# The latent and query phase of an MLA mixer on eight cores: one pipeline by 512 tokens, and an output projection by token block

**Trace summary.** One profiled execution on the slowest core, in us unless ns is written; L12 is line 12 of the kernel. 1 busy time (PEld: TensorE's weight loads), 2 busy tenths in 40 slices (PEclk: granted clock), 3 DMA queues, 4 the chain that ended last, 5 costly groups with the idle time before them and its releaser, 6 DMA issues.

```text
span 6053.5 us, 79966 instructions; the slowest of 8 cores (6023.1 to 6053.5 us)
## 1 busy us (share of the span) xinstructions
PE 5501.3 (91%) x28920; PEld 2630.2 (43%) x29472; DVE 1760.9 (29%) x2648; ACT 1608.0 (27%) x2179; POOL 257.6 (4%) x666
## 2 busy tenths in 40 slices
PE   6999999998999999999999996599658978999798
PEld 2444444654654444444444442244224433444343
DVE  2122123444443122122122112343234422122212
ACT  2111111663562111111121102335233433111211
POOL 0000001001000000000000000000000000000000
PEclk9999999999999999999999998899789999999899
DMA  4245243234235254254243244311522143253432
GB/s 119 39 114 127 39 102 104 42 80 124 50 96 135 39 137 104 39 132 112 39 124 89 39 94 136 87 46 53 162 83 50 56 118 102 39 135 102 136 56 84
DMA packets 237454, 539.03 MB, mean 89 GB/s; under 512 B 19728, under 2 KB 19728, under 8 KB 237072
## 3 DMA queue, kind: packets, MB, share of 16 engines
q1 hardware_dynamic: 190560, 360.82, 18.5%
q0 software_dynamic: 46512, 173.07, 17.1%
HBM read 597.80 MB, written 109.05 MB: 117 GB/s over the span
## 4 chain that ended last, share of the span: by engine, by line
PE 84%; DVE 5%; ACT 4%; DMA 3%; issue 3%; SPq 1%; DVEq 0%; POOL 0%; ACTq 0%; POOLq 0%
PE ps L394 84%; DMA xn<-xs 2%; ACT arena L444 1%; DVE arena L512 1%; ACT arena L912 1%; DVE arena L1285 1%; SPq L406 1%; ACT arena L493 1%; DVE arena L462 1%; DMA xn<-xT 0%; DVE arena L1168 0%; DVE xn L704 0%; DVE rc L1284 0%; DMA outT<-xn 0%; DMA arena<-cosT 0%
## 5 line engine op out<-in xcount | busy, mean ns | idle before, releaser
L394 PE MATMUL ps<-arena,wbf 128*128 128x512 bf16 x19438 | 4357.3, 382 | 112.7 <-DVE arena L512 35.6
L394 PEld LDWEIGHTS ps<-arena,wbf 128*128 128x128 bf16 x19872 | 1939.3, 98 | 2440.8 <-issue 185.6
L572 DVE TENSOR_TENSOR arena<-sg,ps 128x512 bf16<-128x512 f32 x704 | 483.9, 687 | 1924.9 <-PE ps L394 1864.1
L570 ACT ACTIVATE sg<-ps 128x512 f32<-128x512 f32 x704 | 420.3, 597 | 1975.0 <-PE ps L394 1953.0
L394 PE MATMUL ps<-arena 128*128 128x512 bf16 (+6 forms) x3571 | 708.5, 330 | 52.2 <-ACT arena L912 23.8
L394 PE MATMUL ps<-arena,ones_sb 128*128 128x512 bf16 x567 | 191.9, 477 | 331.4 <-ACT arena L444 253.0
L394 PEld LDWEIGHTS ps<-arena 128*128 128x128 bf16 (+1 forms) x3680 | 295.8, 97 | 348.8 <-issue 201.7
L912 ACT ACTIVATE arena<-ps 128x1024 bf16<-128x1024 f32 (+1 forms) x448 | 304.7, 700 | 394.1 <-PE ps L394 387.1
L626 DVE SCALAR_TENSOR_TENSOR rr<-ps,rr 128x512 f32<-128x512 f32 x224 | 154.9, 691 | 758.0 <-PE ps L394 610.7
L1257 ACT ACTIVATE rr<-ps 128x1024 bf16<-128x1024 f32 (+1 forms) x320 | 284.7, 895 | 316.1 <-PE ps L394 313.2
L422 POOL DMA_DIRECT2D wbf<-wblob x314 | 166.4, 530 | 4367.9 <-PE ps L394 4283.7
(11 more groups left out here) (51 smaller groups left out, 1283.6 us busy)
## 6 DMA issues: line engine op xcount, KB each, us to landing
xn<-xs SPq DMA_DIRECT2D x56, 2048.0 KB, 12.3
wbf<-wblob POOLq DMA_DIRECT2D x206, 512.0 KB, 5.3
xs<-rr SPq DMA_DIRECT2D x236, 256.0 KB, 2.8
rr<-xs SPq DMA_DIRECT2D x172, 256.0 KB, 4.2
wbf<-wblob POOLq DMA_DIRECT2D x60, 704.0 KB, 7.0
xn<-xT SPq DMA_DIRECT2D x8, 2048.0 KB, 12.0
rr<-xT SPq DMA_DIRECT2D x64, 256.0 KB, 4.4
xn<-xs SPq DMA_DIRECT2D x64, 256.0 KB, 7.9
```

The source lines that it names most:

```text
L394: sch.add('pe', lambda e: e.matmul(out, lhsT, rhs, start=start, stop=stop, skip_group_check=skip), rd, wr)
L570: sch.add('act', lambda e: e.activation(sgt[:], pg[:], AF.Silu), [pgR], [sgR])
L572: sch.add('dve', lambda e: e.tensor_tensor(av, sgt[:], pu[:], ALU.mult), [sgR, puR], [st['act'][s][1]])
```

**Timings so far.**

| | before |
|---|---|
| time, median of 3 runs | 6052.37 us (6052.3 to 6057.59) |
| profiled execution, time | 6055.09 us |
| profiled execution, span of the slowest core (core 0) | 6053.5 us |
| spans of the 8 cores | 6023.1 to 6053.5 us |
| TensorE (PE) busy | 5501.3 us, 91% |
| VectorE (DVE) busy | 1760.9 us, 29% |
| ScalarE (ACT) busy | 1608.0 us, 27% |
| granted TensorE clock, mean of core 0 | 0.963 |

**Computes.**

```python
for layer in range(DEPTH):                        # 2 layers; D = 1024, S = 2048
    h = h + 0.5 * swiglu(rms_norm(h, ffn1_norm[layer]), ...)
    hn = rms_norm(h, mix_norm[layer])
    if layer < N_A_LAYERS:
        h = h + chunked_relpos_attention(hn, ...)                     # mixer A
    else:
        h = h + mla_attention(hn, w_dq, q_norm, w_uq, w_o, k_nope, k_rope, v, cos, sin)  # mixer B
    h = h + 0.5 * swiglu(rms_norm(h, ffn2_norm[layer]), ...)
    if layer == N_A_LAYERS - 1:
        k_nope, k_rope, v = mla_shared_kv(rms_norm(h, kv_norm), kv_w_down, kv_latent_norm, ...)
return rms_norm(h, final_norm)

def mla_shared_kv(h_kv, w_down, latent_norm, w_up, cos, sin):
    ckr = h_kv @ w_down                           # 1024 -> 256 latent + 64 rotary
    c_kv = rms_norm(ckr[..., :256], latent_norm)
    k_rope = apply_rope(ckr[..., 256:], cos, sin)
    ...                                           # c_kv @ w_up -> k_nope, v for 8 heads of 128

def mla_attention(h, w_dq, q_norm, w_uq, w_o, k_nope, k_rope, v, cos, sin):
    cq = rms_norm(h @ w_dq, q_norm)               # 1024 -> 768
    q = (cq @ w_uq)...                            # 8 heads of 128 + 64, the 64 rotated
    ...                                           # softmax over chunk-causal keys, times v
    return out @ w_o                              # 1024 -> 1024
```

**Change tried.** Mixer B's first phase becomes one pipeline by 512 tokens. The norm for the shared keys is written by items of the stage ahead of it (the last down projection of the FFN, or the last head pair of the other sequence). The stage then goes through the token blocks with the latent and rotary projection, the query norm and the query latent interleaved, over eight PSUM banks instead of two or four, with its Squares by quarters. The prologue does all key and value groups first. The output projection is done by token block within the last head pair (as mixer A has it), in bank 7 until attention has ended; its weights come as four tiles of 2048 columns instead of eight of 1024. The last pair also carries the norm of the next stage, so the last FFN begins without a head of its own. The rotary table has one buffer instead of two. The diff, cut to its core:

```diff
+        def norm_any(x3, xR, C, gcol, out3, outR, n, sq):
+            sq3, sqR = sq
+            st = {}
+
+            def square():
                 sch.add('act', lambda e: e.activation(sq3[:, 0:C, :], x3, AF.Square), [xR], [sqR])
...
+            def total(bank):
+                ps, psR = bank
+                for c in range(C):
+                    MM(ps[:], ones[:], sq3[:, c, :], c == 0, c == C - 1, [sqR, onesR], [psR])
+                rs, rsR = st['rs'] = rstd[nxt('rstd', 2)]
                 sch.add('act', lambda e: e.activation(rs[:], ps[:], AF.Ln, bias=epsc[:, 0:1], scale=1.0 / n),
                         [psR, epsR], [rsR])
                 sch.add('act', lambda e: e.activation(rs[:], rs[:], AF.Exp, scale=-0.5), [rsR], [rsR])
...
+            def scale():
+                rs, rsR = st['rs']
+                for c in range(C):
+                    sch.add('dve', lambda e, c=c: e.scalar_tensor_tensor(
                         out3[:, c, :], x3[:, c, :], gains[:, gcol + c:gcol + c + 1], rs[:], ALU.mult, ALU.mult),
                         [xR, rsR, gR], [outR])
...
+            return square, total, scale
...
+        def wo_tail(wt, slots, near, aos, src, srcR, dst, dstR, t0, bank, key):
+            order = [(s_, i) for s_ in range(4) for i in range(8)]
+            NS = len(slots)
 
             def load(n):
                 if n < len(order):
...
+                    s_, i = order[n]
+                    sl, sR = slots[n % NS]
+                    dma(sl, xview(src, i, t0 + s_), [srcR[t0 + s_][i]], [sR], '%sl%d' % (key, n % NS))
+
+            def group(n):
+                s_, i = order[n]
+                sl, sR = slots[n % NS]
+                w3, wR = wt[i]
+                ao, aoR = aos[s_]
+                po, poR = bank()
+                for a in range(8):
+                    MM(po[:], w3[:, a, :], ao[:, a * 512:(a + 1) * 512], a == 0, a == 7, [wR, aoR], [poR])
+                sch.add('dve', lambda e: e.tensor_tensor(sl, po[:], sl, ALU.add), [poR, sR], [sR])
+                dma(xview(dst, i, t0 + s_), sl, [sR], [dstR[t0 + s_][i]], 'ws%s%d' % (key, n % NS))
+                if n + near >= NS:
+                    load(n + near)
+
+            for n in range(NS):
+                load(n)
+            return group
...
+        def wo_static(key, off):
+            out = []
+            for i in range(2):
+                buf, bR = reg('a', off + i * 2048, 2048)
+                t = windex[(key, 'o', i)]
+                sch.add('pool', lambda e, buf=buf, t=t: e.dma_start(out=buf, in_=wblob[t, :, 0:2048]),
+                        [], [bR], 'wo%d' % i)
+                out.append((buf, bR))
+            return out
...
+        def b_stage(seq, src, srcR, dst, dstR, after):
             st = {}
+            AO0, CQ0, CK0, SET1, KR0 = 16384, 32768, 45056, 49152, 63552
...
-                tk = nxt('tab', 2)
+                tk = 0
...
+            def start_fn(w):
                 st['rope'] = 0
...
+                st['cq'], st['cqR'] = reg('a', CQ0, 6 * S, 4)
...
+                st['ckv'], st['ckvR'] = reg('a', CK0, 2 * S, 4)
...
+                st['kr'] = reg('a', KR0, S)
+                st['tab'] = [reg('s', 0, 1024)]
                 st['osb'] = []
...
+                for k in range(2):
+                    o_, oR = reg('s', 1024 + k * 512, 512)
...
+                rawq = [raw(AO0 + k * 6144, 6) for k in range(2)]
+                rawk = [raw(AO0 + 12288 + k * 2048, 2) for k in range(2)]
+                sqk = [sqb(SET1 + 4096 + k * 1024, 2) for k in range(2)]
+                sqq = [sqb(SET1 + 6144 + k * 3072, 6) for k in range(2)]
+                qn_ = [norm_parts(src, srcR, t0, G_MIX[1], s_, p1_bank, SET1) for s_ in range(4)]
+                wc, wcR = w[0]
...
+                wr, wrR = w[1]
...
+                kvn, cqn = {}, {}
...
+                def down_kv(s_):
+                    cs = slice(s_ * 512, (s_ + 1) * 512)
+                    hn, hR = hn_view(s_), HN[s_]
+                    x3, xR = rawk[s_ % 2]
                     for m in range(2):
...
+                        pp, ppR = p1_bank()
                         for c in range(8):
...
+                            MM(pp[:], wc3[:, c, m * 128:(m + 1) * 128], hn[:, c, :], c == 0, c == 7, [wcR, hR], [ppR])
+                        sch.add('act', lambda e, pp=pp, m=m: e.activation(x3[:, m, :], pp[:], AF.Copy), [ppR], [xR])
+                    kvn[s_] = norm_any(x3, xR, 2, G_LAT, st['ckv'][:, :, cs], st['ckvR'][s_], 256.0, sqk[s_ % 2])
+                    kvn[s_][0]()
+                    kr, krR = st['kr']
+                    tb, tbR = load_tab(s_)
                     for part in range(2):
...
+                        pp, ppR = p1_bank()
                         for c in range(8):
...
+                            MM(pp[:], wr3[:, c, part * 128:(part + 1) * 128], hn[:, c, :], c == 0, c == 7,
+                               [wrR, hR], [ppR])
                         rope_part(part, pp, ppR, tb, tbR)
                     rope_sum(kr[:, cs], krR)
...
+                def q_square(s_):
+                    for f_ in qn_[s_][1]:
+                        f_()
+
+                def q_norm(s_):
+                    qn_[s_][2]()
+                    qn_[s_][3](0, 8)
+                    if s_ + 2 < 4:
+                        qn_[s_ + 2][0]()
+
+                def kv_norm(s_):
+                    kvn[s_][1](p1_bank())
+                    kvn[s_][2]()
+
+                qn_[0][0]()
+                qn_[1][0]()
+                down_kv(0)
+                q_square(0)
+                down_kv(1)
+                kv_norm(0)
+                q_norm(0)
+                q_square(1)
+                down_kv(2)
+                kv_norm(1)
+                q_norm(1)
+                q_square(2)
+                down_kv(3)
+                kv_norm(2)
+
+                def down_q(s_, w):
+                    cs = slice(s_ * 512, (s_ + 1) * 512)
+                    hn, hR = hn_view(s_), HN[s_]
+                    x3, xR = rawq[s_ % 2]
                     for m in range(6):
                         wb, wR = w[m // 2]
                         w3 = wb[:, 0:2048].rearrange('p (c n) -> p c n', c=8)
...
+                        pp, ppR = p1_bank()
                         for c in range(8):
...
+                            MM(pp[:], w3[:, c, (m % 2) * 128:(m % 2 + 1) * 128], hn[:, c, :], c == 0, c == 7,
+                               [wR, hR], [ppR])
+                        sch.add('act', lambda e, pp=pp, m=m: e.activation(x3[:, m, :], pp[:], AF.Copy), [ppR], [xR])
+                    cqn[s_] = norm_any(x3, xR, 6, G_QN, st['cq'][:, :, cs], st['cqR'][s_], 768.0, sqq[s_ % 2])
+                    cqn[s_][0]()
+
+                def cq_norm(s_):
+                    cqn[s_][1](p1_bank())
+                    cqn[s_][2]()
+                st['p1'] = (q_square, q_norm, kv_norm, down_q, cq_norm)
+            step([('b', 'dckv'), ('b', 'drope')], start_fn)
...
+                q_square, q_norm, kv_norm, down_q, cq_norm = st['p1']
+                down_q(0, w)
+                q_norm(2)
+                q_square(3)
+                kv_norm(3)
+                down_q(1, w)
+                cq_norm(0)
+                q_norm(3)
+                down_q(2, w)
+                cq_norm(1)
+                down_q(3, w)
+                cq_norm(2)
             step([('b', 'dq', 0), ('b', 'dq', 1), ('b', 'dq', 2)], dq_fn)
...
+                head_set(0, HN0)
+                gs = proj_groups(0, w, [0, 1, 2, 3, 4, 5, 6, 7])
+                for s_ in range(4):
+                    for g in gs[8 * s_:8 * s_ + 4]:
+                        g()
+                    if s_ == 1:
+                        st['p1'][4](3)
+                head_set(1, SET1)
+                st['ao'] = [reg('a', AO0 + s_ * 4096, 4096) for s_ in range(4)]
+                for s_ in range(4):
+                    for g in gs[8 * s_ + 4:8 * s_ + 8]:
+                        g()
             step([('b', 'kvr', 0), ('b', 'qn', 0)], prologue_fn)
...
+            def last_fn(w):
+                wt = wo_tiles(wo_static('b', CQ0) + list(w))
+                slots = []
+                for k in range(8):
+                    b_, bR = reg('a', CQ0 + 4096 + k * 1024, 1024)
+                    slots.append((b_.bitcast(F32), bR))
+                slots += [(sg[k][0][:], sg[k][1]) for k in range(2)]
+                slots += [reg('s', k * 512, 512) for k in range(2)]
+                late = [False]
+
+                def bank():
+                    return P[nxt('wob', 8)] if late[0] else P[7]
+                group = wo_tail(wt, slots, 6, st['ao'], src, srcR, dst, dstR, t0, bank, 'b')
+                st['bank'] = bank
+                items_ = st['next'][1]
+                todo = []
+                lo = min(n for n in range(len(items)) if items[n][1] == 3 and items[n][0] == 'u')
+                for n in range(lo, len(items)):
+                    pre(n + 2)
+                    run(items_)
```

(177 more changed lines are left out.)

25 lines of the change are left out of this document (4 added, 21 removed).

**Outcome.** The edit saved 2.8% of the run time.

The changed kernel takes 5885.04 us (median of 4 runs, 5882.8 to 6535.4) against 6052.51 us before (median of 4): the ratio is 0.9719, with a 95% interval of 0.9702 to 0.9736, so 2.8% less. The profiled execution's slowest core, core 4, has a span of 5881.3 us where the kernel before had 6053.5 us. The forecast was 5750 us, 5705 to 5800: the direction was right, the gain about half of what was forecast.

A forecast was written before the change was run, and what follows sets the result against it. Mixer B was taken as bound by TensorE, which waits for norms at both beginnings. Gains of 252 (first phases), 57 (FFN head) and 5 (output projection) sum to 314 us, or 5738; with some 12 for stalls, 5750 us, 5705 to 5800.

The forecast's parts named there:

- TensorE waits for norms at both beginnings of mixer B: Mixer B's beginnings: TensorE stands 101 us for whole-block Squares in the first sequence, 212 us over both.
- the first phase falls from 257 to 124 us: Mixer B's latent, query phase and prologue: 257 to 124 us, less 7 for moved norm sums; 126 gained per sequence.
- 112 us of matmuls: Mixer B's first phase: latent, rotary, query latent, remaining norm sum and prologue matmuls take about 112 us at dense pace.
- about 12 us for the first load and the Squares: Mixer B's first phase: time added to the matmuls, as another block's projection fills TensorE during a query norm.
- the query loads, two buffers deep: Mixer B's first phase: they hold each block, keeping 257 us; with single-bank waits, about 6100 us; slower given 0.01.
- the lowered clock comes back: Mixer B's first phase: matmuls between waits ran at a lowered clock, 592 ns against 0.219 us; new phase priced dense.
- the last FFN's head is worth 64 us, less 7 for norm sums: Last FFN's beginning, 4960 to 5100 us: 291 lost matmuls worth 64 us, about 7 returning in the last pair; 57 gained.
- the output projection gains about nothing: Mixer B's output projection, 256 matmuls dense already: gains only filled gaps of the last pair, 0 to 10 us.
- norm sums moved into another stage's tail cost 7 us: 32 norm sums moved from mixer B's first phase into the tail ahead: 7 us; about 7 also in the last pair.

**Why the prediction was wrong.**

**Main cause.** The change made the kernel 2.8% faster (5885.0 us against 6052.5) because TensorE no longer stands for the Squares of whole blocks at mixer B's beginnings (212 us of waiting before, none of it after) and in the last FFN's head. It gained only about half of the forecast 302 us, because the new first phase met a wait that the forecast did not have: each block's rotary table is loaded into a single buffer, and three of the four blocks' tables directly behind a 2 MB load of the query stream. A 256 KB cosine load that takes 2.6 us alone took 18.6, 16.7 and 9.0 us there; VectorE stood 77.5 us for tables in the first sequence, and TensorE, out of free PSUM banks, waited 69 us for rotary products over both sequences, and 22 us for the rotary sums ahead of attention. Asking for each table two blocks ahead, with two buffers, took the kernel to 5805 to 5808 us. That is 77 us, the largest part of the 147 us that the sum missed; by stages of the profiled spans, 127 of 142 us missed lie in the two first phases. The query loads by themselves are the next: with these left out too, the better of two runs took 5768.7 us.

**That TensorE waits for norms at both beginnings of mixer B: right.** The waits for whole-block Squares, 211.7 us before, are gone, and 12 us for Squares by quarters are left.

**That the first phase falls from 257 to 124 us: wrong, the step that failed.** The forecast put 112 us of matmuls and, beside them, "about 12 us for the first load and the Squares". Measured, the phase takes 192 and 198 us, so 80 and 86 us beside the matmuls instead of 12. For the first sequence's 80 the runs show three parts. About 37 us go when tables are asked for ahead (192 to 155 us). A further 24 us go when the query loads are left out too (155 to 130 us). The remaining 18 us are for the most part waits around the latent norms and the prologue's copies, so the 112 us of matmuls were sized about rightly. The sizes of the first two parts hold for that order: with the query loads left out first the phase falls to 143 us, and the tables then account for 13. The forecast did name the query loads, two buffers deep, as a way to fail, but its sum had only the first of them; it had no table in it, although the table's two buffers becoming one stood in the change. Before, the tables hardly cost anything: VectorE waited 6.1 us for them in the first sequence's phase.

**Buffer or order?** Two buffers alone, with the loads still behind the query loads, gained 30 us (5854 to 5858 us). With one buffer and the query loads left out, TensorE's wait for rotary products in the first sequence fell from 33.4 to 0.3 us and the time to 5794 us (5816 in the other run). So standing behind the query loads is the larger part and the single buffer the smaller one. How far the two parts overlap is not settled, since tables and query loads share the queue and each run changes both a little. No run issues the tables from another engine, so it also stays open whether the place on the queue or the sharing of the transfer rate with the query loads makes them late.

**That the lowered clock comes back: only in part.** The granted clock stayed at 0.60 and 0.74 in the stretches with the table waits (eight matmuls took 3.46 us after a stop of 12.3 us), where the sum had taken the dense pace for every matmul. With the tables asked for ahead and the query loads left out, the clock was 1.00 for the first 65 us of the phase, and TensorE issued 93 to 95 matmuls in each 20 us.

**That the last FFN's head is worth 64 us, less 7 for norm sums: about right.** The last FFN became 71 us shorter, and with the old head put back alone the kernel took 5938.8 us in a single run, 54 us more. In that run the two stages concerned give a net of 42 us.

**That the output projection gains about nothing: right.** With the next stage's norm not handed out in it, the second sequence's attention and output projection took 372 us, against 370 before the change.

**That norm sums moved into another stage's tail cost 7 us: right for the FFN, too small for the last pairs.** The FFN ahead of mixer B ended 5.3 us later. The attention stretches with the norm handed out in them took 384 us instead of 366 and 370. The one of the second sequence took 372 without it, so the norm cost 12 us there: with it TensorE waited 7.1 us for the output projection's additions on the single bank, without it 0.2 us.

**What to carry to other kernels.**

When an idle phase is turned into a pipeline, list every small load in it, not only the matmuls and the waits that are being removed: a load that hid in the old idle time can become the new chain. Look in the trace at what its queue carries when it is asked for, and ask for it before the large loads, into a second buffer. An operation that waits for a DMA holds up what stands behind it in its engine's order, and through PSUM banks and shared scratch tiles it reaches the other engines: here 77.5 us of waiting on VectorE became 43.6 us on TensorE (33.4 for rotary products, 10.2 for the rotary sum) and 27.7 us on ScalarE.

**What was unexpected of the hardware.**

A 256 KB load that lands in 2.6 us on an empty queue took 18.6 us when it was issued 1 us after two loads of 2 MB from the same engine, and 16.7 us after one. The Trainium skill, "DMA: Bandwidth & Descriptors", section "Queues, rings and completion order", says that each DMA engine consumes the descriptors of a queue's ring in ring order; the trace agrees, since the small load landed about when the large ones did: the two query loads landed 14.0 and 18.8 us after their issue, the single one 16.2 us. The same page's section "Rules for kernel authors" advises issuing a DMA early and waiting for it late. The run with tables asked for ahead agrees too: there the cosine loads still took 8.0 to 17.1 us from 3700 to 3800 us, and TensorE's wait for rotary products from 3700 to 3960 us was 0.3 us instead of 33.4.
